# A seven-product scheme for the first FFN product in three stages of a float32 decoder trunk

## The diff under test

Seven block products for eight.

Columns 256 to 2815 of gate and up are taken as 5 pairs ("doubles") of 512 gate and 512 up columns; chunk 0 stays as it was. For one pair, x is split in 2x2 blocks (token tile by half of K) and the weights in 2x2 blocks (half of K by gate or up), each 4 k-tiles of 128x512, one unit. Seven products of 4 k-tiles (12 matmuls each) replace eight. GpSimd forms four sums of x blocks once a stage and four sums of weight units per pair. A "form" is a unit as TensorE reads it, loaded or summed: 7 + 2 forms per middle pair, where there were 6 units. VectorE combines the products in five additions per pair, gates 128x512 at once and turns 128x1024 with one instruction in blocks of 32; ScalarE then moves the quadrants with 32 copies. One rest per pair (from the second pair on) is done by GpSimd. Casts and rests of most forms are one instruction of 2048 columns instead of two of 1024. Six raw slots (three in space otherwise used by conv and attention) replace three; the weight ring of these stages has five places, the sixth holds the x sums. Loops are written out on all engines.

```diff
+FAST = (2, 3, 5)
+DOUBLES = 5
+BLOCKS = 7
+SLOTS = 6
+FAST_RING = RING - 1
...
+            self.sums += [(t3, s22, s12, (l22, l12), t3_after), (t2, t3, s11, (l11,), t2_after),
+                          (s12, s12, s11, (), ()), (t2, s21, t2, (l21,), (("rest", b + 2),))]
+            for of, n, slot in (("load", l11, s11), ("sum", m, t3), ("sum", m + 1, t2), ("sum", m + 2, s12),
+                                ("load", l21, s21), ("sum", m + 3, t2), ("load", l22, s22)):
+                self.form(of, n, slot, places)
...
# GpSimd
+                if kind == "turn" and a in FAST:
+                    sum_weights(PLAN.sum0[a])
+                    sum_weights(PLAN.sum0[a] + 1)
                 pool.wait_ge(mean_done, n + 1)
                 nc.gpsimd.tensor_tensor(dst, src, exponent[:, 0:src.shape[-1]], ALU.pow).then_inc(power_done, 1)
...
+                    sum_x(a, 0, region(1, 1), region(1, 0), region(1, 1), ALU.add)
+                    sum_x(a, 1, region(1, 0), region(0, 0), region(1, 0), ALU.subtract)
+                    sum_x(a, 2, region(0, 0), region(1, 1), region(0, 0), ALU.subtract)
+                    sum_weights(m + 2)
+                    sum_x(a, 3, region(0, 1), region(0, 1), region(0, 0), ALU.subtract)
+                    sum_weights(m + 3)
+                    for d in range(1, DOUBLES):
+                        sum_weights(m + 4 * d)
+                        if d > 1:
+                            whole_rest(UNIT0[a] + PAIR_AT[d] + BLOCKS + 1)
+                        for j in range(1, 4):
+                            sum_weights(m + 4 * d + j)
+                    whole_rest(UNIT0[a] + PAIR_AT[DOUBLES] + BLOCKS + 1)
...
# TensorE
+                def product(n, stationary, bank, first):
+                    unit_ready(n)
+                    hi, lo = hi_of(n), lo_of(n)
+                    for k in range(4):
+                        cols = slice(k * BANK, (k + 1) * BANK)
+                        s_hi, s_lo = stationary(k)
+                        mm = pe.matmul(bank, s_hi, hi[:, cols], start=first and k == 0, stop=False, skip_group_check=not first)
...
+                        pe.matmul(bank, s_hi, lo[:, cols], start=False, stop=False, skip_group_check=not first)
+                        mm = pe.matmul(bank, s_lo, hi[:, cols], start=False, stop=k == 3, skip_group_check=not first)
+                    mm.then_inc(product_ready, 1)
...
+                    product(n, x_block(0, 0), pg[:, 0, :], True)
+                    product(n + 1, mixed(0), pt[:, 1, :], True)
+                    product(n + 2, mixed(1), pg[:, 1, :], True)
+                    product(n + 3, mixed(2), pt[:, 0, :], True)
+                    product(n + 4, x_block(0, 1), pg[:, 0, :], False)
+                    product(n + 5, x_block(1, 1), pt[:, 1, :], False)
+                    product(n + 6, mixed(3), pt[:, 0, :], False)
+                    for p in (0,) if d == 1 else (2 * d - 3, 2 * d - 2):
+                        seconds(p, d == 1, False)
...
# ScalarE
+                for d in range(1, DOUBLES + 1):
+                    g, n = pair_index(s, d), u + PAIR_AT[d]
+                    turned = 2 * g
+                    round_form(n + 5)
+                    keep_first(g)
+                    round_form(n + 6)
+                    round_form(n + 7)
+                    round_form(n + 8)
+                    gates_of(g, 0)
+                    if d > 1:
+                        round_form(n + 9)
+                    round_form(n + 9 if d == 1 else n + 10)
+                    gates_of(g, 1)
+                    if d < DOUBLES:
+                        m = n + PAIR_AT[d + 1] - PAIR_AT[d]
+                        round_form(m + 2)
+                        quadrants(g, 0, 2)
+                        hidden_pair(2 * d - 1, turned + 1)
+                        quadrants(g, 2, 4)
+                        round_form(m + 3)
+                        hidden_pair(2 * d, turned + 2)
+                        round_form(m + 4)
...
# VectorE
+                    rest_form(n + 5)
+                    rest_form(n + 6)
+                    combine(g, 1, 3, both_sum, pg[:, 1, :], kept_sum)
+                    combine(g, 2, 3, second_up, pt[:, 1, :], both_sum)
+                    combine(g, 3, 4, second_up, pt[:, 0, :], second_up)
+                    rest_form(n + 7)
+                    rest_form(n + 8)
+                    combine(g, 4, 6, kept_sum, pt[:, 1, :], both_sum)
+                    if d > 1:
+                        rest_form(n + 9)
+                    combine(g, 5, 7, both_sum, pt[:, 0, :], both_sum)
+                    gate_up(g, 0)
+                    gate_up(g, 1)
+                    turn_blocks(g)
```

More of the change, by code:

```diff
@@ L90 @@
 SECOND = {"ffn": FCH, "conv": KT // 2, "attn": KT // 2}
[L92 to L95, removed]
+FAST = (2, 3, 5)
+DOUBLES = 5
+BLOCKS = 7
+FAST_FORMS = 2 + BLOCKS * DOUBLES + FCH
+PAIR_AT = [None] + [2 + BLOCKS * d + max(0, 2 * d - 1) for d in range(DOUBLES)]
+SECOND_AT = [PAIR_AT[1] + BLOCKS] + [PAIR_AT[d] + (2 * BLOCKS + 1 + j if d == 1 else 2 * BLOCKS + 2 + j) + (0 if d < DOUBLES else 0)
+                                     for d in range(1, DOUBLES) for j in range(2)]
@@ new lines, with __init__, take, load @@
+SECOND_AT += [FAST_FORMS - 2, FAST_FORMS - 1]
+SLOTS = 6
+FAST_RING = RING - 1
+FAST_SUMS = 4 * DOUBLES
+class Plan:
+    def __init__(self):
+        self.loads, self.sums, self.forms = [], [], []
+        self.form0, self.load0, self.sum0, self.mixed_after = [], [], [], {}
+        self.last = [-1] * SLOTS
+        self.left = [()] * SLOTS
+        self.landed = [0] * SLOTS
+        self.ring = [-1] * RING
+        for s, (kind, _, _, chunks) in enumerate(STAGES):
+            self.form0.append(len(self.forms))
+            self.load0.append(len(self.loads))
+            self.sum0.append(len(self.sums))
+            if s in FAST:
+                self.fast(s)
+            else:
+                for _ in range(2 * chunks + SECOND[kind]):
+                    self.unit(range(RAW), range(RING))
+        self.rests()
+    def take(self, slots, last, left):
+        slot = min(slots, key=lambda q: (self.last[q], q))
+        before = self.left[slot]
+        self.last[slot], self.left[slot] = last, left
+        return slot, before
+    def load(self, slots, last, left):
+        slot, after = self.take(slots, last, left)
+        if len(self.loads) >= PIECED:
+            self.landed[slot] += 1
+        self.loads.append((slot, self.landed[slot], after))
+        return len(self.loads) - 1
+    def form(self, of, n, slot, places):
+        place = min(places, key=lambda q: (self.ring[q], q))
+        self.forms.append((of, n, slot, place, self.ring[place]))
+        self.ring[place] = len(self.forms) - 1
+    def unit(self, slots, places):
+        n = len(self.forms)
+        load = self.load(slots, n, (("rest", n),))
+        self.form("load", load, self.loads[load][0], places)
+    def fast(self, s):
+        n0, m0 = len(self.forms), len(self.sums)
+        for q in range(RAW, SLOTS):
+            if s != FAST[1]:
+                self.last[q], self.left[q] = n0 - 4, (("taps" if s == FAST[0] else "heads", 0),)
+        self.mixed_after[s] = self.ring[RING - 1]
+        places = range(FAST_RING)
+        self.unit(range(RAW), places)
+        self.unit(range(RAW), places)
+        for d in range(1, DOUBLES + 1):
+            b, m = n0 + PAIR_AT[d], m0 + 4 * (d - 1)
+            every = range(SLOTS)
+            if d == 1:
+                l11 = self.load(range(RAW), b + 3, (("rest", b), ("sum", m + 2)))
+            l12 = self.load(every, b + 3, (("rest", b + 3),))
+            l22 = self.load(every, b + 6, (("rest", b + 6),))
+            t3, t3_after = self.take(every, b + 1, (("rest", b + 1), ("sum", m + 1)))
+            if d > 1:
+                l11 = self.load(every, b + 3, (("rest", b), ("sum", m + 2)))
+            t2, t2_after = self.take(every, b + 5, (("rest", b + 5),))
+            l21 = self.load(every, b + 5, (("rest", b + 4), ("sum", m + 3)))
+            s12, s22, s11, s21 = (self.loads[n][0] for n in (l12, l22, l11, l21))
+            self.sums += [(t3, s22, s12, (l22, l12), t3_after), (t2, t3, s11, (l11,), t2_after),
[3 more added lines that the diff above has]
+                self.form(of, n, slot, places)
+            for _ in range(1 if d == 1 else 2 if d < DOUBLES else 4):
+                self.unit(every, places)
+        self.ring[RING - 1] = n0 + PAIR_AT[DOUBLES] + BLOCKS - 1
+        assert len(self.forms) == n0 + FAST_FORMS
+    def stage(self, n):
+        return max(s for s in range(len(STAGES)) if self.form0[s] <= n)
+    def rests(self):
+        self.whole, self.by_pool, self.hi, self.lo = [], [], [], []
+        hi = lo = pool_lo = 0
+        for n in range(len(self.forms)):
+            s = self.stage(n)
+            k = n - self.form0[s]
+            whole = s in FAST and k > 2
+            by_pool = s in FAST and k in [PAIR_AT[d] + BLOCKS + 1 for d in range(2, DOUBLES + 1)]
```

(238 more changed lines are left out.)

279 lines of the change are left out of this document (185 added, 94 removed).

## The program it belongs to

```python
def _swiglu_ffn(h, w_in, w_out):          # w_in 1024 x 5632, w_out 2816 x 1024
    gu = h @ w_in
    gate, up = jnp.split(gu, 2, axis=-1)
    return (jax.nn.silu(gate) * up) @ w_out

for i in range(2):
    x = x + 0.5 * _swiglu_ffn(_rmsnorm(x, ffn_norm[i, 0]), ffn_w_in[i, 0], ffn_w_out[i, 0])
    h = _rmsnorm(x, mix_norm[i])
    x = x + (_conformer_conv(h, ...) if i == 0 else _diff_attention(h, ...))
    x = x + 0.5 * _swiglu_ffn(_rmsnorm(x, ffn_norm[i, 1]), ffn_w_in[i, 1], ffn_w_out[i, 1])
```

## The kernel as it stood

| | before |
|---|---|
| median of 3 runs | 951.47 us (951.47 to 951.73) |
| span of the profiled execution | 950.0 us |
| own time of the profiled execution | none is given beside the runs above |
| PE busy | 943.8 us (99%), 4392 matmuls |
| DVE busy | 762.9 us (80%) |
| ACT busy | 495.2 us (52%) |
| POOL busy | 102.3 us (11%) |
| mean granted TensorE clock | 0.999 of full speed |
| DVE transposes, 32x128 | x592, 303 ns each, 179.2 us |

### One profiled run, no edit

One profiled execution on the slowest core, in us unless ns is written; L12 is line 12 of the kernel. 1 busy time (PEld: TensorE's weight loads), 2 busy tenths in 40 slices (PEclk: granted clock), 3 DMA queues, 4 the chain that ended last, 5 costly groups with the idle time before them and its releaser, 6 DMA issues.

```text
span 950.0 us, 12305 instructions
## 1 busy us (share of the span) xinstructions
PE 943.8 (99%) x4392; PEld 778.6 (82%) x4392; DVE 762.9 (80%) x1447; ACT 495.2 (52%) x777; POOL 102.3 (11%) x94
## 2 busy tenths in 40 slices
PE   9999999999999999999999999999999999999998
PEld 7888888888978888888888888888778888888887
DVE  5778887879989887878788787877777888878782
ACT  6644353468755454444555344445778745444440
POOL 0100000068802000000000000001333100000000
PEclk9999999999999999999999999999999999999999
DMA  9876555544547636364554636353434545364521
GB/s 326 334 284 238 205 181 216 209 176 148 185 165 248 229 139 259 132 241 157 222 184 163 251 132 254 145 226 134 172 117 150 179 177 219 135 240 158 225 84 45
DMA packets 29548, 182.47 MB, mean 192 GB/s; under 512 B 3520, under 2 KB 3904, under 8 KB 9408
## 3 DMA queue, kind: packets, MB, share of 16 engines
q1 hardware_dynamic: 27360, 175.19, 48.9%
q0 software_dynamic: 2144, 6.70, 2.3%
HBM read 180.83 MB, written 1.05 MB: 191 GB/s over the span
## 4 chain that ended last, share of the span: by engine, by line
PE 98%; DMA 0%; DVE 0%; POOL 0%; ACT 0%; issue 0%; SPq 0%
PE pg L563 17%; PE pg L571 17%; PE pg L567 17%; PE acc L563 13%; PE acc L571 13%; PE acc L567 13%; PE pt L786 2%; PE pt L667 1%; PE acc L893 1%; PE pt L912 1%; DMA raw<-in_units 0%; PE acc L615 0%; PE pt L874 0%; PE acc L620 0%; PE acc L623 0%; PE pt L697 0%
## 5 line engine op out<-in xcount | busy, mean ns | idle before, releaser
L1397 DVE TENSOR_TENSOR w_lo<-raw,w_hi 128x1024 fp32r<-128x1024 f32 x304 | 356.4, 1221 | 18.2 <-ACT w_hi L985 16.9
L985 ACT CAST w_hi<-raw 128x1024 fp32r<-128x1024 f32 x314 | 311.2, 1046 | 20.7 <-DMA raw<-in_units 20.6
L563 PE MATMUL pg<-w_hi,a_hi 128*128 128x512 f32 x720 | 282.6, 392 | 0.0
L571 PE MATMUL pg<-w_hi,a_lo 128*128 128x512 f32 x720 | 280.3, 389 | 0.0
L567 PE MATMUL pg<-w_lo,a_hi 128*128 128x512 f32 x720 | 280.2, 389 | 0.0
L1497 DVE STREAM_TRANSPOSE mix<-hs 32x128 f32<-32x128 f32 x592 | 179.2, 303 | 8.9
L563 PEld LDWEIGHTS pg<-w_hi,a_hi 128*128 128x128 f32 x720 | 135.2, 188 | 28.7 <-issue 1.4
L571 PEld LDWEIGHTS pg<-w_hi,a_lo 128*128 128x128 f32 x720 | 135.2, 188 | 28.1
L567 PEld LDWEIGHTS pg<-w_lo,a_hi 128*128 128x128 f32 x720 | 135.3, 188 | 27.4
L1030 ACT ACTIVATE hs<-pg,rstd 128x256 f32<-128x256 f32 x80 | 37.8, 475 | 160.0 <-PE pg L571 160.0
L1489 DVE SCALAR_TENSOR_TENSOR hs<-pg,rstd,hs 128x256 f32<-128x256 f32 x80 | 38.2, 483 | 101.7 <-ACT hs L1030 101.7
(11 more groups left out here) (161 smaller groups left out, 745.7 us busy)
## 6 DMA issues: line engine op xcount, KB each, us to landing
raw<-in_units SPq DMA_DIRECT2D x157, 1024.0 KB, 5.2
diags<-in_conv_diags SPq DMA_DIRECT2D x8, 512.0 KB, 4.2
raw<-in_units SPq DMA_DIRECT2D x12, 256.0 KB, 7.0
diags<-in_conv_diags POOLq DMA_DIRECT2D x4, 512.0 KB, 4.8
gain<-in_ffn_norm POOLq DMA_DIRECT2D x3, 512.0 KB, 4.8
xs<-in_x SPq DMA_DIRECT2D x4, 256.0 KB, 8.3
gain<-in_mix_norm POOLq DMA_DIRECT2D x2, 512.0 KB, 5.5
xg<-in_conv_b_in POOLq DMA_DIRECT2D x2, 512.0 KB, 4.1
```

Of the source, the lines that this page charges most:

```text
L563: mm = pe.matmul(dst[j], stat_hi, m_hi, start=first, stop=False)
L571: mm = pe.matmul(dst[j], stat_lo, m_hi, start=False, stop=last)
L985: nc.scalar.copy(w_hi[n % RING][:, cols], raw[n % RAW][:, cols]).then_inc(hi_done, 1)
L1397: nc.vector.tensor_tensor(w_lo[n % RING][:, cols], raw[n % RAW][:, cols], w_hi[n % RING][:, cols].bitcast(F32), ALU.subtract).then_inc(lo_ ...
```

## Forecast, written ahead of the run

TensorE was taken to bound the kernel: saving 40.8 us, fully hidden, gives 910.7 us. About 12 us for the ring and stage entries made 923 us, range 911 to 944.

## Timing with the edit

Run time went up by 26.4%.

The changed kernel takes 1203.05 us (median of 4 runs, 1202.24 to 1204.84) where the kernel before takes 951.6 us in the same runs. The ratio is 1.264, 95% interval 1.2622 to 1.2658. The profiled execution took 1204.84 us, its span is 1203.0 us.

The account below looks back on a forecast made before the run.

Parts of the forecast that it names:

- GpSimd 23.5 us, VectorE 26 us: each fits under TensorE's 29.9: Per pair in the changed stages: GpSimd's 23.5 us and VectorE's 26 us of work each fit within TensorE's 29.9 us.
- A ring of 31.0 us, 1.1 over TensorE: Per pair: cast, GpSimd's rest and second sum, then ScalarE to the next cast, 9.4 + 21.6 us; 2.5 us a stage taken.
- Entering a stage costs 1 to 2 us: At each changed stage's entry: waiting for GpSimd's sums of x and of weights adds another 1 to 2 us.
- 180 matmuls, 40.8 us, all on the path: Five pairs in each of three stages: 12 of 96 matmuls fewer per pair, at 0.227 us each, saving 40.8 us.
- The way to slower that was named: Copies at 0.30 us, GpSimd's sums over 5.5 us, a 35 us ring: about 990 us; slower had chance 0.08.

## Looking back

### Why the prediction was wrong

A "step" is the time from one pair of chunks to the next, and a "rest" the subtraction that makes `w_lo`.

- **Main cause.** GpSimd's four sums of weight blocks a pair. They do not run while VectorE reads two operands from SBUF, and they stand in a closed ring: a load, GpSimd's sums and rest, ScalarE's casts and quadrant copies, VectorE's rests, and then the next load into the slot that these set free. With the sums cut to 64 of 2,048 columns the kernel takes 1053.8 us instead of 1203.1. With the sums so cut and 30 of 32 quadrant copies a pair left out as well, it takes 951.2: as much as the 251.5 us lost.
- **The split, in this order of edits.** 30 of 32 copies left out: 1203.1 to 1172.8. VectorE's rests shortened by a quarter as well: 1135.1. These rests replaced by fills of the same length, which read nothing and are not held: 1054.2. Full rests back, and the sums cut instead: 951.2. Alone the fills gave 64 us and the copies 30, together 149. They are two limits of nearly the same height in a step of 44.3 us: 42.2 us in which GpSimd or VectorE has its turn, and 44.2 us once around the ring. With fills alone the step was still 41.8 us; with the copies out alone five of the nine steps ahead of a stage's last one stayed at 44.2 us or more.
- **"GpSimd 23.5 us, VectorE 26 us: each fits under TensorE's 29.9".** This is the step that failed. The two were weighed each for itself, as engines that run side by side. Where a VectorE operation reads two SBUF operands, the times add: one step of 44.3 us holds 42.2 us in which one or the other has its turn. VectorE's operations with an input in PSUM (0.68 to 0.69 us), its transposes (1.244 to 1.248 us) and fills (1.765 us each) are not held; the same gating that takes 0.74 us free takes 5.1 us held. The Trainium skill, "SBUF — State Buffer", section "Who interferes with whom", states this rule: a VectorE instruction with two SBUF inputs contends with a GpSimd instruction that reads SBUF, their shared port pair is an exclusive lock, and the order of issue decides which of the two blocks. The traces here agree, with the numbers above. In the kernel before, GpSimd's ten rests of 1,024 columns met only one such operation, and it was held. A subtraction of 384 columns took 2.40 us, where one of 512 takes 0.68, and ended 0.4 us after GpSimd's rest. That row was there to be read before the change:

```profile
205.07 2.40 DVE L1607 TENSOR_TENSOR h_lo<-mix,h_hi 1x384 fp32r<-1x384 f32 x1 [0.73 <-ACT h_hi L1124]
204.67 2.40 POOL L455 TENSOR_TENSOR w_lo<-raw,w_hi 128x1024 fp32r<-128x1024 f32 x1 [0.24 <-ACT w_hi L985]
```

- **"A ring of 31.0 us, 1.1 over TensorE".** That was one rest and one sum on GpSimd (9.4 us) and then ScalarE's casts and copies (21.6 us). The kind of mechanism was right, the path was not, and it was too short: the ring measures 44.2 us. It leaves ScalarE after two casts and the copies (14.1 us) and goes on through three of VectorE's rests and a small one (7.4 us), a load into the slot that they free (6.0 us), and both of GpSimd's sums with its rest (16.6 us). The rests on VectorE, the load and the first sum were put at nothing. The copies take 0.30 us, not 0.22 (9.9 us a pair for 7.0), and GpSimd's rest is held 2.0 us. A cast was put at 1.8 us; five halves in 4.84 us make it 1.94, and it took 1.91.
- **"Entering a stage costs 1 to 2 us".** Mis-sized. In stage 3 VectorE's transposing of the first pair starts 70.6 us after the stage's start, and 50.4 us with narrow sums and few copies. The serial chain of x sums, casts and rests stands ahead of the second product, and in the changed kernel three rests of 512 columns take 8.3 us there, held by GpSimd, where an unheld one takes 0.68. Even with narrow sums and few copies an entry holds 7.9 us of TensorE's idle time and a lowered clock, and costs 13 us a stage: 39.8 us in three stages, nearly all that the scheme saves.
- **"180 matmuls, 40.8 us, all on the path".** Right in size: with narrow sums and few copies TensorE takes 29.92 us a pair, as forecast, for 32.7 before. In the changed kernel it never showed, as TensorE no longer set the end: its share of the chain of waits went from 98% to 29%.
- **The way to slower that was named.** Copies of 0.30 us and GpSimd's operations over 5.5 us beside a busy VectorE, 990 us. The copies were exactly so, and 7 of GpSimd's 12 rests took 6.6 us. It was still 213 us short, for the load, for VectorE being held in its turn, and for the entries.
- **TensorE's clock** at 0.926 of full speed follows the waits: 0.987 with narrow sums and few copies. In the changed kernel 268 matmuls of 512 columns start 0.43 us after the one before instead of 0.227, an estimated 54 us of TensorE's time. How much of that lay on the path was not isolated.

### What to carry to other kernels

Before work goes to GpSimd, add GpSimd's time to that of VectorE's operations with two SBUF inputs in the same stretch, and compare the sum with the pace of the bottleneck, not each alone (here 42.2 us against 29.9). When slots are freed late and loaded again, walk the ring once around with every load and every in-order neighbour in it. And where one edit gives little, try the pair of edits: two limits of one height hide each other.

### What the runs showed of the hardware that was not expected

- The holding works both ways: VectorE's gatings of 0.74 us take up to 5.10 us beside a GpSimd sum of 2,048 columns, and GpSimd's rest goes from 4.62 to 6.59 us behind a VectorE rest. The profile books the wait as busy time of the one held.
- A fill of 128x2048 float32 on VectorE takes 1.765 us, where a subtraction of the same width takes 2.28 us unheld.
- A ScalarE copy of 32x128 takes 296 ns and a cast of 128x2048 takes 1.91 us: sixty-four times the data for six times the time, so that 32 quadrant copies cost as much as five casts.
